# Attention jobs taken in pairs, and new places in the issue order of a fused decoder kernel

**Profiler page.** The page is one execution under the profiler, slowest core; times in us unless marked ns, Lnnn a source line. Parts: engine busy times, 40 slices in busy tenths (PEclk is TensorE's granted clock), DMA queues, the critical chain, the costliest instruction groups (busy, mean ns, idle before and its releaser), DMA issues.

```text
span 3195.2 us, 57095 instructions; the slowest of 8 cores (3185.7 to 3195.2 us)
## 1 busy us (share of the span) xinstructions
PE 3012.1 (94%) x14584; PEld 1331.3 (42%) x14584; DVE 2056.5 (64%) x3012; ACT 1974.6 (62%) x3981; POOL 1486.3 (47%) x1764
## 2 busy tenths in 40 slices
PE   5588899999999999999999999999999999999999
PEld 1233344444444444444444444444444444444444
DVE  5576377586675766858758484947667483847464
ACT  4567168284682855828547485766757585766743
POOL 4858647265473563735625143333515253442432
PEclk8799899999999999999999999999999999999999
DMA  7689976776767767677564544445454544444444
GB/s 239 200 278 304 287 241 198 236 245 208 242 213 238 239 201 234 201 224 232 186 212 139 183 144 155 162 143 169 142 175 139 181 143 153 162 149 143 144 134 154
DMA packets 224363, 620.98 MB, mean 194 GB/s; under 512 B 26032, under 2 KB 39216, under 8 KB 224048
## 3 DMA queue, kind: packets, MB, share of 16 engines
q1 hardware_dynamic: 205616, 550.21, 54.2%
q10 hardware_dynamic: 18432, 67.12, 6.2%
HBM read 530.98 MB, written 86.25 MB: 193 GB/s over the span
## 4 chain that ended last, share of the span: by engine, by line
PE 66%; ACT 9%; DVE 8%; issue 8%; DMA 5%; POOL 4%; ACTq 0%; DVEq 0%; SPq 0%; POOLq 0%
PE psum L864 30%; PE psum L880 17%; PE psum L844 4%; PE psum L960 3%; PE psum L890 3%; DVE fxn L1210 2%; ACT L969 2%; DVE acc L1244 2%; DMA stage<-w_down 2%; DVE agv L1295 2%; ACT agv L1112 2%; PE psum L792 2%; DVE tu L1277 1%; PE psum L820 1%; PE psum L943 1%
## 5 line engine op out<-in xcount | busy, mean ns | idle before, releaser
L864 PE MATMUL psum<-fxn,wup 128*128 128x512 bf16 x6144 | 1384.0, 381 | 28.1 <-POOL wup L1387 17.1
L1295 DVE SCALAR_TENSOR_TENSOR agv<-psum,ffnc,agv 128x511 f32<-128x511 f32 (+1 forms) x1536 | 1052.9, 740 | 281.9 <-ACT tails_f L1116 280.1
L864 PEld LDWEIGHTS psum<-fxn,wup 128*128 128x128 bf16 x6144 | 600.6, 98 | 770.7 <-issue 73.4
L1112 ACT ACTIVATE agv<-psum,ffnc 128x512 f32<-128x512 f32 x768 | 583.5, 781 | 204.8 <-PE psum L864 142.8
L880 PE MATMUL psum<-actb,wd 128*128 128x512 bf16 x3072 | 692.8, 381 | 17.4 <-POOL actb L1463 9.3
L1463 POOL TENSOR_TENSOR actb<-agv 128x512 bf16<-128x512 f32 x384 | 496.9, 1304 | 267.6 <-ACT agv L1127 264.7
L1000 ACT ACTIVATE sq<-h 128x512 bf16<-128x512 f32 x256 | 157.7, 635 | 547.1 <-DVE h L1205 511.4
L1205 DVE TENSOR_TENSOR h<-psum,h 128x512 f32<-128x512 f32 x256 | 176.6, 690 | 465.3 <-PE psum L880 256.9
L880 PEld LDWEIGHTS psum<-actb,wd 128*128 128x128 bf16 x3072 | 294.1, 98 | 384.9 <-issue 51.7
L1449 POOL TENSOR_TENSOR agv<-agv,hal 128x4 f32<-128x4 f32 x288 | 66.9, 232 | 585.0 <-DVE agv L1295 585.0
L1127 ACT ACTIVATE agv<-agv 128x512 f32<-128x512 f32 x384 | 234.4, 637 | 85.9 <-DVE agv L1295 62.7
(11 more groups left out here) (99 smaller groups left out, 3162.3 us busy)
## 6 DMA issues: line engine op xcount, KB each, us to landing
wup<-w_up_b SPq DMA_DIRECT2D x360, 512.0 KB, 3.7
wd<-w_down_b SPq DMA_DIRECT2D x240, 384.0 KB, 3.6
stage<-w_up SPq DMA_DIRECT2D x96, 512.0 KB, 7.1
stage<-w_down SPq DMA_DIRECT2D x64, 384.0 KB, 5.9
lw<-w_in_b SPq DMA_DIRECT2D x77, 256.0 KB, 4.6
lw<-w_gate_b SPq DMA_DIRECT2D x77, 256.0 KB, 4.5
lw<-w_out_b SPq DMA_DIRECT2D x56, 352.0 KB, 6.5
h<-x ACTq DMA_DIRECT2D x32, 512.0 KB, 11.0
```

The lines of the kernel that those rows point to most:

```text
L864: i = pe.matmul(bk, w[:, k, g, :], f_xn[:, k, :], start=k == 0, stop=k == KD - 1)
L1112: act.activation(out=acc[:, g, :], in_=ps[b], func=AF.Identity, bias=ffnc[:, l, ch, 3:4], scale=ffnc[:, l, ch, 2:3]).then_inc(facc_full)
L1295: dve.scalar_tensor_tensor(out=acc[:, g, 1 + tap:T], in0=ps[b][:, 0:T - 1 - tap], scalar=ffnc[:, l, ch, 1 - tap:2 - tap], in1=acc[:, g, 1 ...
```

**Old kernel.**

| what | value |
|---|---|
| time, median of 3 | 3212.99 us (3206.13, 3212.99, 3504.81) |
| profiled execution, time and span | 3196.8 us, 3195.2 us |
| busy share: PE, DVE, ACT, POOL | 94%, 64%, 62%, 47% |
| PE busy, 0 to 150 us | 75.2 of 150 us |
| PE busy, 150 to 500 us | 308.7 of 350 us |
| PE busy, 500 to 1700 us | 1156.4 of 1200 us |
| PE busy, 1700 to 3100 us | 1380.6 of 1400 us |
| granted clock, 50 to 150 us | 0.76 and 0.69 of full |
| one exponential `pT<-psum`, one mask `pT<-pT` | 603 ns, 659 ns |

**Computes.**

```python
scores = jnp.einsum('bnqhgd,bnkhd->bnhgqk', qb, kband).astype(jnp.float32) * scale
...
scores = jnp.where(mask[None, :, None, None], scores, MASK_VALUE)
sink = sinks.astype(jnp.float32).reshape(1, 1, N_KV_HEADS, GROUP, 1, 1)
m = jnp.maximum(jnp.max(scores, axis=-1, keepdims=True), sink)
p = jnp.exp(scores - m)
denom = jnp.sum(p, axis=-1, keepdims=True) + jnp.exp(sink - m)
probs = (p / denom).astype(v.dtype)
o = jnp.einsum('bnhgqk,bnkhd->bnqhgd', probs, vband)
```

**Patch.** Attention jobs go in pairs: at one place TensorE does the four score matmuls of two jobs, then, with `LAG = 1`, the value and sum matmuls of the two jobs of the place before, and the normalisation (`normo`) goes at that same place. There are 9 places for up to 8 pairs instead of 20. The buffers of exponentials go from 3 pairs to 4 (`NP`). The first two slots have tables of places of their own, the casts of the first FFN weights have places (`AHEAD_AT`), and most of the other tables' numbers move, among them those for the next tile's load and normalisation, the down products and the stores.

```diff
--- before.py
+++ after.py
@@ -37,7 +37,7 @@
 NW = 5
 NWD = 4
 NA = 4
-NP = 3
+NP = 4
 NSUM = 6
 TAB_EXP = "natural_log_exp_and_others"
 TAB_GELU = "gelu_apprx_tanh_and_others"
@@ -166,56 +166,86 @@
             cast(uses[n - 3][0] if n >= 3 else ("lnorm", 0, 0, "r"), "light", u, i, cols)
     for l in range(2):
         for c in range(N_EARLY[0] if l else 0, NPAIR):
-            cast(("up", 0, l, 0, c - 2) if c >= 2 else ("fnorm", 0, l, 0), "up", ("up", 0, l, 0, c), 0, 2048)
+            cast(("up", 0, l, 0, c - 2) if c >= NUP else ("ahead", l, c), "up", ("up", 0, l, 0, c), 0, 2048)
         for n in range(N_EARLY[1] if l else 0, 2 * KD):
             m, half = n // 2, n % 2
             if m < 2:
-                at = ("up", 0, l, 0, NPAIR - 6 + n)
+                at = ("ahead", l, NUP + n)
             else:
                 at = ("down0" if half == 0 else "down", 0, l, 0, m - 1)
             cast(at, "down", (("down0", "down")[half], 0, l, 0, m), 0, NPAIR // 2 * 128)
     out = []
     for u in order:
-        out += ahead.get(u, []) + [("wc", "early", u, 0, u[4]) if u[0] == "early" else u]
+        out += ahead.get(u, [])
+        if u[0] != "ahead":
+            out.append(("wc", "early", u, 0, u[4]) if u[0] == "early" else u)
     return out
 
 
 SLOT = 40
-ROPE_AT = 2.95
+AHEAD_AT = [39.2, 39.3, 42, 58, 58.5, 61, 63.5]
+ROPE_AT = -0.05
 LEAD = {
     "light": 2,
     "up": 1,
     "down": 1,
 }
 TAIL = 32
-LAG = 2
-R_AT = {
-    "rhalo": [-2.0],
-    "rin": [-1.05, -1.0, -0.95, -0.85, 2.9, 5.0, 6.0, 7.1, 12.05, 13, 15],
-    "rgate": [-0.8, -0.3, -0.2, 0.1, 8.15, 8.75, 9.1, 12.85, 15.55, 16.7, 17.85],
+LAG = 1
+R0_AT = {
+    "rin": [-1.05, -1.0, -0.95, -0.85, 2.9, 5.0, 6.0, 7.6, 11, 12.55, 14.5],
+    "rgate": [-0.8, -0.3, -0.2, 0.1, 8.15, 8.75, 9.1, 12.85, 15.55, 15.7, 17.85],
     "rblk": [0.5, 1.6, 3.6, 9.7, 10.7, 11.6, 18.2, 18.7],
     "rexp": [4, 12.1, 20],
-    "rsqrt": [5.6, 6.6, 13.6, 14.2, 21.1, 22.1],
+    "rsqrt": [5.5, 6.5, 13.6, 14.2, 21.1, 22.1],
+    "rscan": [7, 7.1, 8.2, 9.2, 14.2, 15.2, 16, 18.1, 24.6, 25.0, 26.2],
+    "rout": [27.6, 29.1, 31, 31.05, 32.1, 33.5, 34.5, 37],
+    "fsq": [30.15, 31.2, 32.2, 34.1, 35.1, 37.1, 37.6, 37.7],
+}
+R1_AT = {
+    "rhalo": [-5.0],
+    "rin": [-1.05, -1.0, -0.95, -0.85, 2.45, 2.9, 6.0, 7.1, 12.05, 13, 15],
+    "rgate": [-0.8, -0.3, -0.2, 1.1, 9.1, 9.15, 9.75, 12.85, 15.55, 16.7, 18.85],
+    "rblk": [0.5, 1.6, 3.6, 9.7, 10.7, 11.6, 18.2, 18.7],
+    "rexp": [4, 12.0, 19.9],
+    "rsqrt": [5.6, 6.6, 13.6, 14.2, 21.1, 21.1],
     "rscan": [7, 7.1, 8.2, 9.2, 14.2, 15.2, 16, 18.1, 24.5, 24.9, 26.1],
     "rout": [27.6, 28.1, 31, 31.05, 33.1, 33.5, 34.5, 37],
-    "fsq": [30.15, 31.2, 32.2, 34.1, 35.1, 37.1, 37.6, 37.7],
+    "fsq": [30.15, 31.2, 32.2, 35.1, 35.15, 37.1, 37.6, 37.8],
...
+R_AT = {
+    "rhalo": [-2.0],
+    "rin": [-1.05, -1.0, -0.95, -0.85, 2.9, 4.0, 5.0, 7.1, 12.05, 13, 15],
+    "rgate": [-0.9, -0.4, -0.3, 0.0, 7.65, 8.05, 9.0, 12.75, 15.45, 16.6, 17.75],
+    "rblk": [0.5, 1.6, 3.6, 9.7, 10.7, 11.6, 18.2, 18.7],
+    "rexp": [4, 12.1, 20],
+    "rsqrt": [5.7, 6.6, 13.6, 14.2, 21.1, 22.1],
+    "rscan": [6, 7.1, 8.2, 9.2, 14, 14.2, 15.2, 18.1, 24.5, 24.9, 26.1],
+    "rout": [27.6, 28.1, 31, 31.3, 33.35, 33.5, 34.5, 37],
+    "fsq": [29.15, 30.2, 31.2, 33.85, 36.1, 36.15, 36.6, 36.7],
+    "fnorm": [-0.7],
+    "fxn": [-0.1],
+    "fhalo": [-0.1],
+    "gelu": [(0.9, (0,)), (2.4, (1,)), (2.9, (2,)), (3.9, (3,)), (5.15, (4,)), (8.15, (5,)), (9.4, (6,)), (9.9, (7,)), (10.4,
+             (8,)), (11.4, (9,)), (11.4, (10,)), (11.9, (11,)), (12.9, (12,)), (15.15, (13,)), (15.9, (14,)), (17.65, (15,)),
              (18.3, (16,)), (19.3, (17,)), (19.8, (18,)), (19.8, (19,)), (22.8, (20,)), (22.8, (21,)), (23.3, (22,)), (23.8,
              (23,))],
 }
 A_AT = {
-    "rope": [-1.4],
-    "proj": [-1.25, -0.9, -0.5, -0.4, 1, 2, 3.35, 3.35, 4.65],
+    "rope": [-1.9],
+    "proj": [-1.25, -0.9, -0.5, -0.4, -0.35, 1, 3.25, 3.35, 3.65],
     "vproj": [0.05],
     "ms": [-0.8, -0.7, -0.3, 1.1, 2.1, 3.1, 3.6, 5.1, 5.6],
-    "rot": [-0.1, 0.9, 0.95, 2.8, 2.85, 3.55, 7.05, 8.55, 9.05],
-    "job": [22, 23, 23.75, 24.75, 25.1, 26.6, 27.0, 27.5, 28.0, 28.5, 28.75, 29.0, 29.25, 29.5, 30.0, 30.5, 31.0, 31.5, 32,
-            32.51],
-    "oproj": [32.1, 33, 35.0, 36.5, 37.5, 37.5, 37.5, 38.5],
+    "rot": [-0.1, 0.9, 0.95, 2.8, 2.85, 3.8, 7.3, 8.55, 9.05],
+    "job": [22, 24.75, 25.1, 27.0, 27.05, 29.0, 29.75, 30.25, 31.0],
+    "oproj": [32.1, 33, 35.0, 36.5, 37.5, 37.5, 37.5, 37.5],
     "fsq": [33.1, 34.1, 35.0, 36.0, 37.5, 37.55, 39.1, 39.1],
     "fnorm": [-0.6],
     "fxn": [-0.55],
...
 EARLY_LIGHT = True
 N_EARLY = (24, 16)
 EARLY_AT = [80, 319.8]
 STORE_AT = {
-    "r": [27.2, 28.45, 34.45, 35.85],
+    "r1": [28.45, 34.45, 35.75, 35.8],
+    "r": [27.2, 28.45, 34.45, 35.95],
     "a": [28.7, 28.75, 33.3, 33.35],
 }
+
+
+def recurrent_at(k):
+
+    return (R0_AT, R1_AT, R_AT)[min(k, 2)]
 
 
 def light_plan(light):
@@ -255,7 +310,7 @@
     kind, s, t = light
     plan = []
     if kind == "r":
-        at = R_AT
+        at = recurrent_at(SLOT_OF[light])
         if t:
             plan += [(at["rhalo"][0], ("rhalo", s, t))]
         for name in ("rin", "rgate", "rscan"):
@@ -271,13 +326,13 @@
         for name in ("proj", "ms", "rot"):
             plan += [(at[name][n], (name, s, t, n)) for n in range(NCH)]
         jobs = attn_jobs(t)
+        pairs = [jobs[i:i + 2] for i in range(0, len(jobs), 2)]
         for i, place in enumerate(at["job"]):
-            if i < len(jobs):
-                plan += [(place, ("score", s, t) + jobs[i]), (place, ("prob", s, t) + jobs[i])]
-            if 0 <= i - LAG < len(jobs):
-                plan += [(place, ("pv", s, t) + jobs[i - LAG])]
-            if 0 <= i - LAG - 1 < len(jobs) and jobs[i - LAG - 1][1] == len(attn_groups(t)[jobs[i - LAG - 1][0]][2]) - 1:
-                plan += [(place, ("normo", s, t, jobs[i - LAG - 1][0]))]
+            if i < len(pairs):
+                plan += [(place, ("score", s, t) + job) for job in pairs[i]] + [(place, ("prob", s, t) + job) for job in pairs[i]]
+            if 0 <= i - LAG < len(pairs):
+                plan += [(place, ("pv", s, t) + job) for job in pairs[i - LAG]]
+                plan += [(place, ("normo", s, t, q)) for q, n in pairs[i - LAG] if n == len(attn_groups(t)[q][2]) - 1]
         plan += [(at["oproj"][m], ("oproj", s, t, m)) for m in range(KD)]
     plan += [(at["fsq"][m], ("fsq", s, int(kind == "a"), t, m)) for m in range(KD)]
     return plan
@@ -286,7 +341,10 @@
 def norm_plan(light, now):
 
     kind, s, t = light
-    at = R_NEXT if now is None or now[0] == "r" else A_NEXT
+    if now is None:
+        at = X0_AT
+    else:
+        at = (R0_NEXT, R1_NEXT, R_NEXT)[min(SLOT_OF[now], 2)] if now[0] == "r" else A_NEXT
     plan = [(at[name][m], (name, s, t, kind, m)) for name in ("lsq", "lxn") for m in range(KD)]
     return plan + [(at["xload"], ("xload", s, t, kind)), (at["lnorm"], ("lnorm", s, t, kind))]
 
@@ -294,7 +352,9 @@
 def ffn_plan(ffn, light):
     s, l, t = ffn
     now = "r" if light is None or light[0] == "r" else "a"
-    at = R_AT if now == "r" else A_AT
+    at = recurrent_at(SLOT_OF[light] if light else len(LIGHTS)) if now == "r" else A_AT
+    if light and SLOT_OF[light] == 1:
+        now = "r1"
     plan = [(at["fnorm"][0], ("fnorm", s, l, t)), (at["fxn"][0], ("fxn", s, l, t))]
     if t:
         plan += [(at["fhalo"][0], ("fhalo", s, l, t))]
@@ -321,6 +381,7 @@
             units += norm_plan(LIGHTS[k + 1], light)
         plan += [(SLOT * k + at, u) for at, u in units]
     early = early_pieces()
+    plan += [(place, ("ahead", 0, n)) for n, place in enumerate(AHEAD_AT)]
     first, last = EARLY_AT
     plan += [(first + (last - first) * n / len(early), u) for n, u in enumerate(early)]
     return with_casts([u for _, u in sorted(plan, key=lambda entry: entry[0])])
@@ -485,7 +546,7 @@
     p_s = [buf(f"pT{i}", [T], BF16) for i in range(4)]
     assert place["at"] <= end
     place["at"] = one + (KD + 4 * 4) * T * 2
-    p_s += [buf(f"pT{i}", [T], BF16) for i in range(4, 6)]
+    p_s += [buf(f"pT{i}", [T], BF16) for i in range(4, 8)]
     place["at"] = end
     while len(stage) < NSTAGE:
         staging()
@@ -675,7 +736,7 @@
     lay_out([(u, 0, 2048) for u in order if u[0] == "up"], "up", NUP)
     lay_out([(u, 0, NPAIR // 2 * 128) for u in half_list], "down", NWD)
     n_early = [0] * NSTAGE
-    assert all(u[1] == "early" for u in wc_list[-NSTAGE:])
+    assert not sum(N_EARLY) or all(u[1] == "early" for u in wc_list[-NSTAGE:])
     for k, u in enumerate(wc_list):
         if u[1] == "early":
             n_early[k % NSTAGE] += 1
```

(33 more changed lines are left out.)

**Forecast.** The prediction took TensorE to set the pace beside attention, and casts and DMA to bound the start. From 3210 us it took 22 for changes of shape and 10 for places, added 3 for waits: 3181 us, range 3157 to 3210.

**Effect.** The kernel now needs 0.85% less time.

| | before | after |
|---|---|---|
| executions that are compared | 3213.0, 3206.1 us | 3184.5, 3185.8 us |
| ratio, 95% interval | | 0.9915 [0.9888, 0.9942] |
| span of the profiled execution | 3195.2 us | 3183.0 us |
| PE busy | 3012.1 us, 94% | 3015.0 us, 95% |

Two of four executions on each side had a die at a lower clock (up to 3541.4 us) and are left out of the comparison; with them the medians are 3258.4 and 3246.8 us, the latter above the stated range of 3157 to 3210. The change makes the kernel 0.85% faster, about 27 us (19 to 36).

What follows compares the result with a forecast made beforehand.

Steps and rivals of the forecast that it cites:

- What bounds the kernel: Beside attention: TensorE, busy 97 to 99% from the second layer on, sets the pace; only its work or gaps matter.
- The price of a change of shape: TensorE in attention: each change of shape between matmuls costs about 0.11 us.
- The number of changes: Attention tiles of 16 jobs: 50 changes before, 25 with pairs; about 197 fewer over eight tiles, 22 us off.
- The new waits: Attention: four exponentials and four masks come at once and scores hold four banks, adding 3 us of waits.
- The rest of the places: Start and recurrent stage: own places for two slots win back part of TensorE's waits, put at 10 us.
- The attention term: Attention: 22 us saved by fewer changes of shape, against 3 us of new waits.
- The route to the other side: Attention value products wait 0.4 us for masks at each of 62 pairs, 25 us; start loses 10: about 3223 us.

Runs made afterwards that it cites:

- the attention part alone: Kernel before with the pairing, the attention slots' table, their down products and their next tile's normalisation changed; ratio 0.9955 [0.9939, 0.9970].

**Why the prediction was right in its main cause and off in its terms.**

The main cause of the measured gain, 0.85% or 25 to 27 us, is that TensorE changes its shape less often in attention: 132 changes fewer over seven slots, which gave back 15 us of gaps. With only the pairing and the places of the attention slots changed, the kernel was 0.45% faster, 14 us of the 25 us that the whole change gave on the same chip (ratio 0.9921). With all the new places and single jobs it was 0.12% faster, with an interval that reaches 1.

- **What bounds the kernel.** The prediction held that TensorE sets the pace beside attention, so that time falls only with its gaps. It does: seven attention slots went from 1246.3 to 1233 us, with eight matmuls fewer (1.7 us) between the cuts, so 11 to 12 us came with the same work. Busy time fell by 16 to 22 us at a clock like that of before, since the page counts the loss at a change of shape as busy.
- **The price of a change of shape**, 0.11 us by the rows of before, was right. In the changed kernel two jobs took 1.53 us from the first score to the next full matmul; with the same places and the products of the two jobs alternating it took 1.76, for two changes more. The Trainium skill, "TensorEngine Tiling (Array Packing)", section "Key Properties", states it as a rule: "Changing tiling mode (not just tile) drains the TensorE". The trace agrees: two jobs' score matmuls in one mode follow at 0.216 us, and in the changed kernel it is 0.09 to 0.13 us (medians) at each change between full, half-row and half-column matmuls.
- **The number of changes** was the step that failed, in size. The prediction counted 50 a tile before and 25 after, about 197 fewer in eight tiles (194, with the 14 jobs of the two first tiles), from the table of places, and put 22 us on it. By the trace there were 304 before and 172 after in seven slots, 43 and 25 a tile: places of single jobs often fell side by side (28 times values were followed by scores directly), and such neighbours already shared an entry. The count after was right. The 132 fewer changes gave back 15 us of gaps around attention products (38.9 to 23.6 us, from the starts); at the same rate eight tiles make 17 to 18, not 22.
- **The new waits**, predicted at 3 us and by masks, were of that size but of another kind. With the pairing alone the value products did wait for masks, 6.3 us, and for banks, 5.3 us, and only 6.8 us were left over seven slots. The moved places took those waits away and cost another: up products wait for VectorE, 14 times, 9.7 us in all. These places are made for pairs. With single jobs they lengthened the seven slots by 6 us for the same matmuls. Over the seven slots, 15 us of gaps less about 4 us of other delays, net (from the starts), is the 11 to 12 seen for the same matmuls.
- **The rest of the places**, set at 10 us, brought about as much, but more of it in the recurrent stage, which the prediction named, than in the first two slots, whose own tables it gave as the means. For the same matmuls the six recurrent slots took 1208 to 1210 us in three kernels with the old places and 1198 to 1201 us in the five with the new ones, so 7 to 12 us. TensorE's wait of its partial-row gate matmuls for VectorE, 17 to 19 us before on three cores, was 5 to 12 us on them in two profiles of the changed kernel. At the start the first FFN begins 9 us sooner (186 to 177 us), and the next slot takes 5 us longer on average; 1.7 us of both are eight projection matmuls that moved from the one to the other. What is left there, about 4 us by the mean of the two groups, isn't clear of the 5 us by which kernels with the same order of work differ. So the start, where the first two slots have tables of their own, gained little over the old order. Without those tables the changed kernel was 0.61% faster than before in place of 0.79 to 0.85%: they keep the new general places from costing 6 us or more.
- **The sum.** 22 + 10 - 3 = 29 us were forecast for 25 to 27 measured, and the two times that are compared are 3184.5 and 3185.8 us, 4 above the stated 3181. The attention term, 22 less 3, was too large by 5 us against the 14 that the attention part alone gave. That the sum came so near is in part luck: the 10 us were set without a working, with the first two slots as the means, and the recurrent slots behind them brought most. The route to the other side, value products held up by bunched masks, is real: it took half of the gain away as long as the down products stayed at their old places.

Open is which of the moved places makes the up products wait for VectorE (the projections', the rotations' or the down products'), and which of the recurrent slots' places shortens them. Neither was tried alone. With the new places and single jobs the up products that wait stand 7 and 32 us after the slot's first one, among the projections and ahead of all down products of the slot, which points away from those but does not rule them out.

**What to carry to other kernels.**

Count the changes between full, half-row and half-column matmuls in the order in which TensorE really meets them, not in the table that makes the order; each one that goes is worth about 0.11 us where TensorE sets the pace. A regrouping and the places around it are one change: here the pairing alone gave 9.6 us, the new places alone 4 us with an interval that reaches nothing, and both together 25 to 27. Where full matmuls stand between a group's scores and its values, the exponentials and masks are hidden; check the last group of each tile, where the pairing alone ran out of them and waited 0.2 to 0.4 us for a mask again and again.

**What the runs showed that was not expected.**

- The start differs between executions and kernels with the same order of work by 5 us (424 to 429 us to the second FFN), the attention slots by under 1 us (1232.3, 1232.5, 1232.5 and 1233.1 us in four kernels with the same attention tables). A gain of a few microseconds is read from the latter in one profile, and from the former not in two.
- The granted clock can be mildly lower in one set of executions: one die at a mean of 0.978 in the first profile of the changed kernel, at 0.985 in the second. The window from 900 to 1100 us stood at 0.97 on core 3, and the last matmul of the median core started at 3168.7 us the first time and at 3162.4 the second.
- TensorE's busy time in the page depends on the clock and on the changes of shape. On one core it was 3012.1 us before, 3015.0 in the changed kernel at a clock of 0.976 and 2989.8 in the same kernel at 0.985.
